# Three prompt tiles in one pass beside the first fifty pairs, the sample alone in a later pass

## The chip, the core and the metric

The kernel runs on one core of a Trainium2 chip. A core has five engines with a program each: TensorE (PE, with its weight loads shown apart as PEld), VectorE (DVE), ScalarE (ACT), GpSimd (POOL) and SyncE (SP), which here issues the plain transfers; POOL issues the gathers. All transfers share 16 DMA engines. The metric is the device time of one execution in microseconds, lower is better.

## What is computed

One layer of a transformer trunk, for a prompt of 512 rows (four tiles of 128 rows, t = 0 to 3) and for 8 sample rows (t = 4, `SAMPLE`), width 1024, all in fp32. Cut to what matters here:

```python
def trunk_layer(h, pos, s0, nsa_fn, mk, mv, lw):
    hn = rms_norm(h, g_mix)
    rq, rk, rv, rg, nq, ck, cv, sk, sv, wk, wv, gates = mixer_projections(hn, pos, w_in)
    ...                                                   # retention and sparse attention
    h = h + mixer_output(...)                             # cat (1024 wide) @ w_out
    h = h + mem_attend(rms_norm(h, g_mem), mk, mv, w_mq, w_mo)
    h = h + peer_ffn(rms_norm(h, g_ffn), p_wq, p_keys, p_u, p_v)

def peer_ffn(hn, wq, subkeys, u, v):                      # per row, 8 heads
    q = (xc @ wq)...; s = q . subkeys                     # key scores
    ...                                                   # top 16 of 16 x 16 candidates per head
    act = gelu(einsum('cd,chkd->chk', xc, u[expert]))
    return einsum('chk,chkd->cd', g * act, v[expert])
```

For each of 512 rows, 8 heads pick 16 experts; the row of `peer_uv` of each picked expert (u and v side by side, 2048 words, 8 KB) is gathered from memory.

## The kernel before

Everything that comes ahead of the expert stage (projections, both kinds of attention of the prompt, the output, memory attention and expert queries of tile 0) takes the first 530 us or so and is not touched. The rest is one long loop over 260 **pairs** (`PAIRS`): 32 tile-heads (`n` = 8 t + head) with 8 pairs each, and 4 pairs for the sample near the end. A pair p handles two expert slots: POOL gathers two blocks of 128 rows x 2048 words (1 MB each) into a ring of `RING` = 7 buffers; DVE forms one dot product per row and block (L2544); ACT and DVE make the gelu and the coefficients; PE multiplies them into the sum of the tile (`prompt_rows`, L1548, 16 matmuls), and its last matmul frees the two ring buffers. POOL issues the gather of ring block r only when block r - 7 was freed. At the second pair of each new tile (pairs 65, 129, 193) DVE adds the finished sum to `h` (`add_sum`, L2600) before PE may begin the next one.

All other work is written as **background**: on PE, ACT and DVE a generator yields step numbers, and step k runs on each engine with pair k (`advance`). On PE step k stands between the matmuls of pair k - 1 and those of pair k, so it stands in the way of pair k if it is long. What sets the order is thus these hand-written numbers.

A background pass over a group of tiles has these parts: output (`output_piece`, L1149: `cat` @ `w_out`, two 512-column halves, each in two parts of 4 matmuls), the norm and its transposes (`transpose_rows`, L915), memory queries (`memory_query`, L1163: 4 groups of 8 matmuls, as many columns as the group has rows), memory units (`unit_steps`: scores L1172, transposed weights L1191, values L1181; 4 per tile), memory output (`memory_output`, L1201: 2 groups of 4 matmuls per tile), expert queries (`expert_query`, L1214: 8 groups of 8 matmuls, again as many columns as rows) and key scores (`key_scores_of`, L1228). Before, the passes were:

- `front`, tile 0, ahead of the loop;
- `mid`, tiles 1 and 2 (256 rows), steps 0 to 45;
- `back`, tile 3 and the sample (136 rows), from step `BACK_OUT` = 131 to about 172;
- `tail`, the rest of the sample's pass (memory keys from step 173, its own memory output, expert queries with 8 columns).

Between them, steps 46 to 126 hold the sample's sparse attention and retention (`SAMPLE_AT`, `KEYS_AT`, `VALUES_AT`, `STATE_AT`). The weights of each pass are loaded by SP into two banks of 2 MB each (`load_half`, L745; the lists `LOADS` say which load comes how-manieth into which bank), each load after the last use of what stood there; a 1024-column matrix needs both banks. Tile t's heads are routed one tile-head ahead of their gathers, so the key scores of tile 1 are wanted by pair 48, those of tile 3 by pair 176, those of the sample by pair 224.

Of the kernel before, what the change touches and what calls it, by code (L numbers as in the profile page):

```python
# [107 lines left out]
HNS_AT = SAMPLE_ROWS + 18  # L108
# [34 lines left out]
def trunk_kernel(nc, a, c, out):  # L143

    with ExitStack() as ctx:
# [165 lines left out]
        key_scores |= {(3, four): base.part(NT * D_IN + (3 + four) * D, D) for four in range(2)}  # L311
# [45 lines left out]
        class Group:  # L357
# [16 lines left out]
            def out_index(self, t, half):  # L374
                if self.home is None:
                    return 2 * t + half
                return 2 * self.tiles[0] + 2 * half + self.tiles.index(t)
# [50 lines left out]
        mid.hnT = base.part(XW - KC * mid.width, KC * mid.width).take(KC, mid.width)  # L428
        mid.catT = {t: mid.hnT[:, :, mid.at[t]:mid.at[t] + P] for t in mid.tiles}
        mid.qT_m = ar.take(HM, mid.width)  # L430
        mid.oT_m = ar.take(HM, mid.width)
        mid.hn = {t: cat[:, t, :] for t in mid.tiles}
# [9 lines left out]
        back.m_probs = ar.take(3, NMEM)  # L442
        back.m_probsT = ar.take(2, NMEM)
        back.hn = {t: hn3[:, t, :] for t in back.tiles}
        tail.hnT, tail.qT_p, tail.oT_m, tail.hn = back.hnT, back.qT_p, back.oT_m, back.hn
# [149 lines left out]
        class Order:  # L595
# [5 lines left out]
            def __call__(self, ins):  # L601
# [17 lines left out]
        tail.mo_in = load_in(tail.home[1], "last mo")  # L619
        tail.wq_in = [load_in(r, "last wq") for r in tail.home]  # L620
# [17 lines left out]


# [10 lines left out]
        def _(sp):  # L650
# [118 lines left out]
            sp.wait_ge(mo_done, 6)  # L769
            load_half(mid.home[1], wq[:, :, halves[1]])  # L770

            sp.wait_ge(ps_done, 4 * 3)
# [29 lines left out]
            sp.wait_ge(out_done, 2 * PT)  # L802
# [94 lines left out]
        def _(pe):  # L897
# [403 lines left out]
            def output_steps(grp, at):  # L1301
                order = [(t, half, part) for half in range(2) for t in grp.tiles for part in range(2)]
                for i, (t, half, part) in enumerate(order):
                    yield max(at + i, 0)
                    if grp is back and i == 1:
                        cat_transposes(SAMPLE)
# [1473 lines left out]
```

## Time and profile before

| | |
|---|---|
| time, median of 3 runs | 2049.16 us (2046.89 to 2050.1) |
| the profiled execution's own time | 2048.12 us |
| span of the profile (first to last instruction) | 2046.3 us |
| the loop, first to last pair (541.5 to 2027.6 us) | 1486.1 us |
| bytes by DMA, whole execution | 661.02 MB |
| busy share of the span | PE 67%, PEld 30%, DVE 63%, ACT 20%, POOL 32% |
| mean granted TensorE clock | 0.725 |

The page's slices divide the span in 40 stretches of 51.2 us. A digit is a busy share in tenths. The loop fills slices 10 to 39. An engine's busy share says little about what ends a stage; the DMA row and the GB/s row beside it say in which slices the 16 DMA engines were full. In the trace a fp32 matmul stands as two instructions, so `prompt_rows` is 32 there and a group of 8 matmuls is 16.

### The profile page before, as it was taken

The page shows a single profiled execution, that of the slowest core. Times are in us where ns is not written, and L with a number is a line of the kernel's source. Part 1 is how long each engine was busy: PE and PEld are TensorE (multiplying, and loading weights), DVE is VectorE, ACT ScalarE, POOL GpSimd, SP SyncE. Part 2 cuts the span into 40 slices and gives each one's busy share as a digit, 9 for nine tenths or more (in the row PEclk, how much of TensorE's full clock was granted, in tenths as well). Part 3 has the DMA queues.
Part 4 walks back from the last instruction along what each step waited for, and adds up shares of the span by engine and source line. Part 5 has one row for each costly group of instructions (what it writes and reads, how often), then busy time and mean ns, then how long its engine had stood idle before and what let it go on. Part 6 is the DMA issues. An engine that isn't in the chain of part 4 may idle for free. (4 is left out here: it accounts for less than half of the span.)

```text
span 2046.3 us, 32633 instructions
## 1 busy us (share of the span) xinstructions
PE 1369.4 (67%) x12543; PEld 622.2 (30%) x12543; DVE 1296.1 (63%) x4087; ACT 413.4 (20%) x1262; POOL 657.9 (32%) x560
## 2 busy tenths in 40 slices
PE   7999898887955775357556442755565648577652
PEld 3444765545522242012121110222242214241100
DVE  2301146731677877686776688777767676679756
ACT  3011254632121221012101101021211100211101
POOL 0000000000234444746543344334444433344441
PEclk9999878999976877568656655766687855655565
DMA  8221540064699999989999998999999989999996
GB/s 252 82 82 59 149 156 1 14 216 174 249 416 413 400 415 403 405 363 412 416 409 409 366 401 323 404 415 414 414 412 411 407 349 415 414 406 416 409 402 249
DMA packets 132466, 661.02 MB, mean 323 GB/s; under 512 B 24840, under 2 KB 32296, under 8 KB 65008
## 3 DMA queue, kind: packets, MB, share of 16 engines
q0 software_dynamic: 78016, 562.07, 67.7%
q1 hardware_dynamic: 54200, 96.74, 13.8%
q8 instruction: 100, 1.64, 0.3%
q14 instruction: 54, 0.44, 0.1%
q10 hardware_dynamic: 96, 0.13, 0.0%
HBM read 652.75 MB, written 10.33 MB: 324 GB/s over the span
## 5 line engine op out<-in xcount | busy, mean ns | idle before, releaser
L883 POOL DMA_INDIRECT arena<-in_peer_uv,expert x512 | 610.9, 1193 | 1093.1 <-PE row_sum L1548 711.4
L2544 DVE CUSTOM_DVE_ANT_0 arena<-arena 128x1024 f32<-128x1024 f32 x520 | 637.8, 1227 | 371.5 <-DMA arena<-in_peer_uv,expert 362.8
L1548 PE MATMUL row_sum<-arena 32*32 32x512 f32 x8192 | 446.3, 909 | 591.0 <-DVE arena L2580 561.0
L1548 PEld LDWEIGHTS row_sum<-arena 32*32 32x32 f32 x8192 | 70.3, 125 | 802.1 <-DVE arena L2580 766.7
L1761 ACT ACTIVATE arena<-arena 128x2 f32<-128x2 f32 x260 | 53.3, 205 | 1110.6 <-DVE arena L2544 1110.5
L937 PE MATMUL bank<-arena 128*128 128x512 f32 (+2 forms) x288 | 101.1, 578 | 0.0
L937 PE MATMUL row_sum<-arena 128*128 128x512 f32 (+3 forms) x272 | 96.8, 559 | 0.0
L1214 PEld LDWEIGHTS bank<-arena 128*128 128x128 f32 x448 | 81.4, 254 | 34.7 <-issue 30.8
L1214 PE MATMUL bank<-arena 128*128 128x128 f32 (+2 forms) x448 | 90.4, 358 | 1.5 <-ACT arena L1604 0.8
L1149 PE MATMUL bank<-arena 128*128 128x512 f32 (+1 forms) x160 | 76.6, 628 | 0.7 <-issue 0.7
L1764 ACT ACTIVATE arena<-arena 128x2 f32<-128x2 f32 x260 | 53.3, 205 | 106.2 <-DVE arena L2550 106.1
L858 POOL DMA_INDIRECT arena<-in_cache_cmp_k,blk_idx x2 | 2.0, 1002 | 198.6 <-PE bank L937 198.6
L2563 DVE TENSOR_TENSOR arena<-arena 128x64 f32<-128x64 f32 x256 | 57.6, 225 | 7.3 <-DVE arena L2553 0.2
L937 PEld LDWEIGHTS bank<-arena 128*128 128x128 f32 (+1 forms) x288 | 44.0, 169 | 54.6 <-issue 53.1
L937 PEld LDWEIGHTS row_sum<-arena 128*128 128x128 f32 (+1 forms) x272 | 43.0, 171 | 51.8 <-issue 50.1
L2580 DVE SCALAR_TENSOR_TENSOR arena<-arena 128x64 f32<-128x64 f32 x256 | 56.6, 221 | 0.1
L2550 DVE SCALAR_TENSOR_TENSOR arena<-arena 128x2 f32<-128x2 f32 x260 | 40.6, 156 | 9.1 <-ACT arena L1761 6.0
L1995 DVE TENSOR_TENSOR arena<-arena 128x256 f32<-128x256 f32 (+5 forms) x20 | 6.4, 320 | 61.3 <-ACT arena L1625 61.1
L2544 DVE DVE_READ_ACCUMULATOR2_ANT arena<- 128x1 f32 x520 | 42.6, 82 | 0.0
L1149 PEld LDWEIGHTS bank<-arena 128*128 128x128 f32 (+1 forms) x160 | 27.6, 180 | 48.3 <-issue 48.3
L1666 ACT ACTIVATE arena<-arena 128x128 f32<-128x128 f32 (+3 forms) x64 | 35.4, 555 | 33.4 <-DVE arena L2095 33.3
L2553 DVE TENSOR_TENSOR arena<-arena 128x2 f32<-128x2 f32 x260 | 40.2, 154 | 0.0
(322 smaller groups left out, 1962.2 us busy)
## 6 DMA issues: line engine op xcount, KB each, us to landing
arena<-in_peer_wq SPq DMA_DIRECT2D x8, 2048.0 KB, 28.8
arena<-in_w_in SPq DMA_DIRECT2D x6, 2048.0 KB, 7.9
arena<-in_w_mo SPq DMA_DIRECT2D x4, 2048.0 KB, 19.6
arena<-in_w_out SPq DMA_DIRECT2D x4, 2048.0 KB, 16.1
arena<-in_peer_uv,expert POOLq DMA_INDIRECT x512, 10.4
arena<-in_w_mq SPq DMA_DIRECT2D x3, 2048.0 KB, 29.0
arena<-in_w_out SPq DMA_DIRECT2D x8, 512.0 KB, 14.1
arena<-in_cache_mem_k SPq DMA_DIRECT2D x2, 2048.0 KB, 19.9
```

The lines of the kernel that those rows point to most:

```text
L883: pool.indirect_dma_start(out=ring[k], out_offset=None, in_=a["peer_uv"], in_offset=bass.IndirectOffsetOnAxis(ap=idx, axis=0)).then_inc(ro ...
L937: ins = pe.matmul(bank[at:at + R, 0:w], hnT[:, k, t * P:t * P + R], w_last[:, k, :] if last else w_buf[:, i % 2, k, 0:w], start=(k < step) ...
L1149: ins = pe.matmul(banks[b][0:R, :], grp.catT[t][:, k, 0:R], grp.w_out(k, half), start=(k == 0), stop=(k == KC - 1))
L1214: ins = pe.matmul(bank[:, 0:cols.stop - cols.start], grp.wq(k, hh), grp.hnT[:, k, cols], start=(k == 0), stop=(k == KC - 1))
L1548: ins = pe.matmul(row_sum[y][o * QUARTER:(o + 1) * QUARTER, cols], spread[tokens, p % SPREADS, y, :], ring[k][tokens, D + half * 512:D + ( ...
L1761: act.activation(gelu_w[:, c0:c0 + 2], act_p[:, c0:c0 + 2], ACT.Square, scale=GELU_A ** 0.5).then_inc(act_squared, 1)
L1764: act.activation(gelu_w[:, c0:c0 + 2], gelu_w[:, c0:c0 + 2], ACT.Tanh, scale=GELU_B).then_inc(gelu_tanh, 1)
L2544: return dve.tensor_tensor_reduce(out=ring[k][:, 0:D], in0=ring[k][:, 0:D], in1=other, scale=1.0, scalar=0.0, op0=ALU.mult, op1=ALU.add, a ...
L2550: stt(out=gelu_w[:, cols], in0=gelu_w[:, cols], scalar=1.0, in1=act_p[:, cols], op0=ALU.add, op1=ALU.mult).then_inc(gelu_in, 1)
L2553: gate_mark(tt(gated_x[:, cols], act_p[:, cols], half_gate[:, cols], ALU.mult))
L2563: gate_mark(tt(gated_spread[:, p % 2], ident4.unsqueeze(1).broadcast_to((P, 2, QUARTER)), gated_x[:, pair_cols(n, x)].unsqueeze(2).broadca ...
L2580: ins = stt(out=spread[:, p % SPREADS], in0=gelu_w[:, cols].unsqueeze(2).broadcast_to((P, 2, QUARTER)), scalar=1.0, in1=gated_spread[:, p ...
```

## The change

`mid` takes tiles 1, 2 and 3 (384 rows) in one pass, steps 0 to 49; `back` is the sample alone (8 rows), from `BACK_OUT` = 135; `tail` is gone and its parts belong to `back`. The output parts of `mid` come three in two steps, its memory units four in three steps, and the memory output of its tiles at steps 24, 28 and 31 lies among the units (`merged`). Everything of the sample between steps 46 and 131 moves by 2 to 4 steps later, and its memory keys begin at 150 where it was 173. Loads: one load of `w_mo` and two halves of `wq` go, so bank 0 has 8 loads where it had 9, bank 1 has 9 where it had 11. Some buffers get other places in SBUF; the arithmetic is the same.

```diff
-SAMPLE_AT = 46
-PAGES_AT = 51
-KEYS_AT, VALUES_AT, KIND_DONE = (61, 97), (83, 110), (93, 116)
-STATE_AT = 117
-BACK_OUT = 131
-MEM_KEYS_AT = 173
+MID_UNITS = 18
+MID_ROWS = {1: 24, 2: 28, 3: 31}
+MID_QUERIES = 37
+SAMPLE_AT = 50
+PAGES_AT = 53
+KEYS_AT, VALUES_AT, KIND_DONE = (65, 101), (87, 114), (97, 120)
+STATE_AT = 121
+BACK_OUT = 135
+MEM_KEYS_AT = BACK_OUT + 15
 MEM_VALUES_AT = MEM_KEYS_AT + 22
...
-        mid = Group(2, (1, 2), 2, (0, 1))
-        back = Group(3, (3, SAMPLE), 2, (1, 0))
-        tail = Group(4, (3, SAMPLE), 2, (0, 1))
+        mid = Group(2, (1, 2, 3), 2, (0, 1))
+        back = Group(3, (SAMPLE,), 2, (1, 0))
...
-        LOADS = [["mid out", "mid mq", "mid wq", "back out", "back mo", "back wq", "keys", "values", "last wq"],
-                 ["front mo", "mid out", "mid mo", "mid wq", "back out", "back mq", "back wq", "keys", "values",
-                  "last mo", "last wq"]]
+        LOADS = [["mid out", "mid mq", "mid wq", "back out", "keys", "values", "back mo", "back wq"],
+                 ["front mo", "mid out", "mid mo", "mid wq", "back out", "back mq", "keys", "values", "back wq"]]
...
+        def unit_at(at, i):
+            return at + 3 * i // 4
+
+        def out_parts(grp, at):
+            order = [(t, half, part) for half in range(2) for t in grp.tiles for part in range(2)]
+            return [(at + (2 * i // 3 if grp is mid else i), *what) for i, what in enumerate(order)]
...
-            sp.wait_ge(out_done, 4)
+            sp.wait_ge(out_done, 2 + 3)
             load_half(mid.home[0], w_mq)
-            sp.wait_ge(out_done, 6)
+            sp.wait_ge(out_done, 2 + 6)
             load_half(mid.home[1], w_mo_rows)
...
-            sp.wait_ge(out_done, 2 * NT)
-            load_half(back.home[1], w_mo_rows)
-            sp.wait_ge(qm_done, 3 * HM)
-            load_half(back.home[0], wq[:, :, halves[0]])
-            sp.wait_ge(mo_done, 2 * PT)
-            load_half(back.home[1], wq[:, :, halves[1]])
...
-                yield from output_steps(mid, -2)
-                yield from unit_steps(mid, 15, mid.tiles)
-                yield from row_steps(mid, 27, mid.tiles)
-                yield from expert_steps(mid, 35, mid.tiles)
+                yield from output_steps(mid, 0)
+                yield from merged(unit_steps(mid, MID_UNITS, mid.tiles), *[row_steps(mid, t, at) for t, at in MID_ROWS.items()])
+                yield from expert_steps(mid, MID_QUERIES)
...
-                yield BACK_OUT - 3
-                cat_transposes(3)
+                yield BACK_OUT - 1
+                cat_transposes(SAMPLE)
                 yield from output_steps(back, BACK_OUT)
-                yield from unit_steps(back, BACK_OUT + 17, (3,))
-                yield from row_steps(back, BACK_OUT + 25, (3,))
-                yield from expert_steps(back, BACK_OUT + 31, (3,))
```

PE's program where the loop begins, before: L1136 is the transposes of `cat`, L1149 the output parts of `mid`, L1548 the 16 matmuls of one pair.

```order
L1136 MATMUL bank<-arena 128x128 x16
L1149 MATMUL bank<-arena 128x512 x12
L1548 MATMUL row_sum<-arena 32x512 x16
L1149 MATMUL bank<-arena 128x512 x4
L1548 MATMUL row_sum<-arena 32x512 x16
```

The same place after the change (L1145, L1158 and L1545 are the same three lines of code).

```order
L1145 MATMUL bank<-arena 128x128 x24
L1158 MATMUL bank<-arena 128x512 x8
L1545 MATMUL row_sum<-arena 32x512 x16
L1158 MATMUL bank<-arena 128x512 x4
L1545 MATMUL row_sum<-arena 32x512 x16
L1158 MATMUL bank<-arena 128x512 x8
```

Two tiles had 8 parts, of which three stood ahead of the first pair and one between pairs after that; three tiles have 12, in turn two and one between pairs, to step 7.

PE's program where the expert queries of `mid` begin, before: L915 is the last transposes of the norm, L1214 one group of expert queries.

```order
L915 MATMUL bank<-arena 128x128 x8
L1548 MATMUL row_sum<-arena 32x512 x16
L1214 MATMUL bank<-arena 128x256 x8
L1548 MATMUL row_sum<-arena 32x512 x16
L1214 MATMUL bank<-arena 128x256 x8
```

And after (L924, L1545 and L1223 are these lines).

```order
L924 MATMUL bank<-arena 128x128 x8
L1545 MATMUL row_sum<-arena 32x512 x16
L1223 MATMUL bank<-arena 128x384 x8
L1545 MATMUL row_sum<-arena 32x512 x16
L1223 MATMUL bank<-arena 128x384 x8
```

The places between pairs are as many as before, 8, and each group is half as wide again; the memory queries (4 groups) differ in the same way.

SP's queue from the second half of the late `w_out` load on, before, with what each issue waits for.

```order
L745 DMA arena<-in_w_out 128x8x512 [waits s_stored]
L745 DMA arena<-in_w_mq 128x8x512 [waits out_done]
L745 DMA arena<-in_w_mo 128x4x1024 [waits out_done]
L745 DMA arena<-in_peer_wq 128x8x512 [waits qm_done]
L745 DMA arena<-in_peer_wq 128x8x512 [waits mo_done]
L815 DMA arena<-in_cache_mem_k 128x4x1024 [waits qp_done] x2
L815 DMA arena<-in_cache_mem_v 128x4x1024 [waits m_keyT_done] x2
L745 DMA arena<-in_w_mo 128x4x1024 [waits m_oT_done]
L745 DMA arena<-in_peer_wq 128x8x512 [waits m_oT_done]
```

And after.

```order
L761 DMA arena<-in_w_out 128x8x512 [waits s_stored]
L761 DMA arena<-in_w_mq 128x8x512 [waits out_done]
L824 DMA arena<-in_cache_mem_k 128x4x1024 [waits out_done]
L824 DMA arena<-in_cache_mem_k 128x4x1024 [waits qm_done]
L824 DMA arena<-in_cache_mem_v 128x4x1024 [waits m_keyT_done] x2
L761 DMA arena<-in_w_mo 128x4x1024 [waits m_oT_done]
L761 DMA arena<-in_peer_wq 128x8x512 [waits m_oT_done]
```

Three loads of 2 MB are gone between the query weights and the cached keys, and the keys wait for earlier work.

## Rows read from the trace of the kernel before

**Rows 1.** Page, part 2: the span in 40 equal slices.

```profile
DMA  8221540064699999989999998999999989999996
GB/s 252 82 82 59 149 156 1 14 216 174 249 416 413 400 415 403 405 363 412 416 409 409 366 401 323 404 415 414 414 412 411 407 349 415 414 406 416 409 402 249
```

**Rows 2.** Windows: stretch and length, busy us by engine, PEclk, DMA share, GB/s.

```profile
541.50:2027.60 1486.10, 883.50 (x10170) 343.27 (x10168) 1100.76 (x3521) 242.48 (x859) 646.80 (x545) 0.65 1.00 401
...
693.00:720.00 27.00, 21.70 (x192) 7.47 (x192) 22.66 (x70) 6.15 (x17) 11.34 (x10) 0.90 1.00 392
747.00:787.00 40.00, 34.02 (x366) 21.82 (x366) 30.34 (x102) 5.53 (x26) 19.63 (x16) 0.99 1.01 416
895.00:922.00 27.00, 15.55 (x192) 5.60 (x176) 24.85 (x71) 5.16 (x16) 11.65 (x10) 0.75 0.79 314
1205.00:1268.00 63.00, 20.23 (x320) 2.89 (x320) 57.41 (x140) 5.47 (x22) 28.70 (x20) 0.50 0.89 328
1281.00:1297.00 16.00, 4.72 (x71) 1.64 (x69) 15.74 (x44) 1.79 (x6) 4.61 (x4) 0.50 0.98 379
1310.00:1560.00 250.00, 155.50 (x1743) 68.92 (x1742) 180.12 (x586) 49.97 (x165) 100.03 (x87) 0.72 1.01 413
```

**Rows 3.** DMA issues: queue, operation, count, KB each, median us from issue to landing.

```profile
arena<-in_peer_wq SPq DMA_DIRECT2D x8, 2048.0 KB, 28.8
...
arena<-in_w_mo SPq DMA_DIRECT2D x4, 2048.0 KB, 19.6
...
sc_cat<-arena SPq DMA_DIRECT2D x2, 16.0 KB, 20.5
```

**Rows 4.** The gathers' line, time from issue to landing.

```profile
DMA to landing us min/median/max: 6.6/10.4/17.9
```

**Rows 5.** PE in order of time, expert queries: start, us, instructions [idle before].

```profile
744.71 1.15 PE L1548 MATMUL row_sum<-arena 32*32 32x512 f32 x32
745.79 3.72 PE L1214 MATMUL bank<-arena 128*128 128x256 f32 x16
749.52 1.15 PE L1548 MATMUL row_sum<-arena 32*32 32x512 f32 x32
...
754.52 1.15 PE L1548 MATMUL row_sum<-arena 32*32 32x512 f32 x32 [0.19 <-DVE arena L2580]
```

**Rows 6.** PE in order of time: 128 columns (ahead of the loop), 512 columns (memory output).

```profile
515.27 3.74 PE L1214 MATMUL row_sum<-arena 128*128 128x128 f32 x32
...
694.73 5.08 PE L1201 MATMUL bank<-arena 128*128 128x512 f32 x8
...
700.81 3.70 PE L1201 MATMUL bank<-arena 128*128 128x512 f32 x8
```

**Rows 7.** PE in order of time, the loop's first output parts and pairs.

```profile
555.03 1.15 PE L1548 MATMUL row_sum<-arena 32*32 32x512 f32 x32
...
587.77 1.63 PE L1548 MATMUL row_sum<-arena 32*32 32x512 f32 x32 [2.95 <-DVE arena L2580]
```

**Rows 8.** PE in order of time, one pair and one memory unit.

```profile
662.10 1.15 PE L1548 MATMUL row_sum<-arena 32*32 32x512 f32 x32 [1.35 <-DVE arena L2580]
663.19 0.70 PE L1172 MATMUL bank<-arena 128*128 128x256 f32 x2
663.73 0.38 PE L1191 MATMUL bank<-arena 128*128 128x128 f32 x2
663.94 0.61 PE L1181 MATMUL bank<-arena 128*128 128x128 f32 x4
```

**Rows 9.** DVE in order of time, the sum of tile 0 at pair 65.

```profile
903.04 7.72 DVE L2600 TENSOR_TENSOR arena<-arena,row_sum 128x512 f32<-128x512 f32 x11
```

**Rows 10.** SP's issues in order of time, at the end of the sample's retention.

```profile
1256.66 0.61 SPq L745 DMA_DIRECT2D arena<-in_w_out  x1
1270.42 0.47 SPq L794 DMA_DIRECT2D sc_cat<-arena  x1
...
1292.14 0.31 SPq L797 DMA_DIRECT2D arena<-sc_cat  x1
```

More of the change, by code:

```diff
@@ L310, in trunk_kernel @@
         key_scores |= {(2, 0): base.part(XW - D, D), (2, 1): base.part(NT * D_IN + 2 * D, D)}
-        key_scores |= {(3, four): base.part(NT * D_IN + (3 + four) * D, D) for four in range(2)}
+        key_scores |= {(3, 0): base.part(NT * D_IN + 3 * D, D), (3, 1): base.part(r2 + 4 * D, D)}
         key_scores |= {(SAMPLE, four): base.part(AREA2 + four * D, D) for four in range(2)}
@@ L441, in trunk_kernel @@
         back.oT_m = ar.take(HM, back.width)
[L442 to L445, printed above, removed]
+        back.hn = {SAMPLE: cat[:, SAMPLE, :]}
         ar = base.part(AREA2, AREA2W)
@@ L634, in trunk_kernel, with merged, scores_at @@
         N_SROWS = 5 + 4 + 1
+        def merged(*chains):
+            at = [next(chain) for chain in chains]
+            while min(at) < STEPS_DONE:
+                k = at.index(min(at))
+                yield at[k]
+                at[k] = next(chains[k], STEPS_DONE)
+        def unit_at(at, i):
[3 more added lines that the diff above has]
+            return [(at + (2 * i // 3 if grp is mid else i), *what) for i, what in enumerate(order)]
+        def scores_at(grp, at):
+            return [(at + H + 1 + i + (four if i == 2 else 0), t, four) for i, t in enumerate(grp.tiles) for four in range(2)]
         def advance(steps, last):
@@ L1301, in output_steps @@
             def output_steps(grp, at):
[L1302 to L1306, printed above, removed]
+                for when, t, half, part in out_parts(grp, at):
+                    yield max(when, 0)
                     output_piece(grp, t, half, part)
+                done = at + (8 if grp is mid else 7)
                 for i, t in enumerate(grp.tiles):
-                    yield at + 9 + 2 * i
+                    yield done + 2 * i
                     transpose_rows(grp.hn[t][0:rows_of(t)], rows_of(t))
                 for hh in range(HM):
-                    yield at + 12 + hh
+                    yield done + 2 * len(grp.tiles) + hh
                     memory_query(grp, hh)
@@ L1514, in background @@
                     b, half = divmod(i, 2)
-                    pe.matmul(claim(half)[:, :], row_of[0:DB, b, :], tail.hn[SAMPLE][0:DB, half * 512:(half + 1) * 512],
+                    pe.matmul(claim(half)[:, :], row_of[0:DB, b, :], back.hn[SAMPLE][0:DB, half * 512:(half + 1) * 512],
                               start=True, stop=True).then_inc(hns_done, 1)
@@ L2245, in output_steps @@
             def output_steps(grp, at):
-                for i in range(4):
-                    half, y = divmod(i, 2)
-                    t = grp.tiles[y]
-                    yield at + 2 * i + 2
-                    residual(grp, out_done, out_added, t, half, grp.out_index(t, half))
-                    if i == 3:
-                        tile_norm(grp, grp.tiles[0], MEM)
-                yield at + 10
-                tile_norm(grp, grp.tiles[1], MEM)
+                pieces = [(t, half) for half in range(2) for t in grp.tiles]
+                adds_at, norms_at = ((1, 3, 4, 5, 7, 8), (7, 9, 11)) if grp is mid else ((2, 4), (6,))
+                todo = sorted([(when, 0, i) for i, when in enumerate(adds_at)] + [(when, 1, i) for i, when in enumerate(norms_at)])
+                for when, which, i in todo:
+                    yield at + when
+                    if which:
+                        tile_norm(grp, grp.tiles[i], MEM)
+                    else:
+                        t, half = pieces[i]
+                        residual(grp, out_done, out_added, t, half, grp.out_index(t, half))
             def unit_steps(grp, at, tiles):
@@ L2396, in background @@
                 mem_norm(back, PT * HM, ms_probs[0:32, :])
-                yield from row_steps(tail, SAMPLE_ROWS, (SAMPLE,))
+                yield from row_steps(back, SAMPLE, SAMPLE_ROWS)
                 yield STEPS_DONE
```

180 lines of the change are left out of this document (77 added, 103 removed).

## The prediction

> **What bounds the kernel now.** I read the page's slices first, then windows, then single engines. In the slices of the loop the DMA row stands at 9 nearly throughout and the GB/s row near 410, with dips at 363, 366, 323 and 349 [rows 1]. Over the whole loop 401 GB/s are moved [rows 2]: 1486.1 us x 0.401 = 596 MB. At the 413 to 416 GB/s of its undisturbed stretches (1310 to 1560 us, 747 to 787 us) this would take 1433 to 1443 us, so the DMA engines bound the loop, and 43 to 53 us of it are time in which they ran short of work. That gives a simple account: the time changes by the bytes that go, divided by about 413 GB/s, plus whatever DMA time is newly lost. A pair's 2 x 1 MB (2.10 MB) set the pace of 5.0 us that two successive pairs show (749.52 to 754.52) [rows 5].
>
> When does the DMA lose time? When the ring of seven runs dry because rows are freed late. The clearest case is the sum of tile 0: DVE is taken for 7.72 us [rows 9], and from 895 to 922 us 314 GB/s pass where 413 could [rows 2], which is 27 x (1 - 314/413) = 6.5 us lost. So a delay of about 7.7 us costs nearly all of itself; the ring absorbs about 1 us. Gathers take 10.4 us from issue to landing in the median and 6.6 at the least [rows 4], so at the very best 3.8 us could be absorbed. I take 1 us for each stretch of delay and keep 3.8 as the other end.
>
> **The change part by part.**
>
> Bytes. Three loads of 2048 KB go (one `w_mo`, two halves of `wq`), all from the pass at 131 to 172 [rows 3]. There the DMA was full (413 GB/s, share 1.01, over 250 us) [rows 2], so each was paid in full, even though it stood beside PE work: 3 x 2.097 MB / 0.413 = **-15.2 us**. What PE did there for tile 3 was hidden and gains nothing by going; an engine that waits for data is not made faster.
>
> Expert queries, steps 37 to 44. Between two pairs PE runs one group. With 256 columns a group takes 3.72 us, and from one pair's matmuls to the next, with no idle time, it is 749.52 - 744.71 = 4.81 us [rows 5]: just under the pace of 5.0. What is 384 wide doesn't stand in the trace. Its neighbours: 3.74 us for 32 instructions of 128 columns (117 ns), 3.72 for 16 of 256 (232 ns), 3.70 for 8 of 512 (463 ns) [rows 5, 6]. That is 0.91 ns per column throughout, so 384 columns are 348 ns, a group is 16 x 0.348 = 5.57 us, and a pair 4.81 + 1.85 = 6.66 us. Bounds: 3.72 (as 256) and 7.4 (as 512); I take the line through the three, since it passes all of them. Over eight pairs this is 8 x 1.66 = 13.3 us beyond the DMA's pace; less 1 us for the ring and some 1 us in which the second half of `wq` (issued at step 32, 28.8 us to landing [rows 3]) is still under way, **+11.5 us**. Nothing else is to be loaded there. Ends: 9 (3.8 absorbed) and 14 (a first group as slow as the 5.08 against 3.70 us [rows 6], in a stretch with a granted clock of 0.90 [rows 2]).
>
> The Trainium skill speaks against this reckoning, and for the change. "TensorE: Matmul & The Clock Gate", Part 2 (What happens when you issue a matmul), keeps the weight load apart from the matmul so that one load serves many moving columns; wider groups would then cost less per column. The three rows show no such saving at 128 to 512 columns. By that rule, carried so far that 384 columns cost what 256 did, this term and the next would be 0; it is a rival below.
>
> Memory queries, steps 14 to 17: the same widths, four groups, 4 x 1.66 = 6.6, less 1: **+5.5 us** (3 to 7). The first half of `wq` is issued only when the last of these queries is done, so it can't fill the gap.
>
> Output parts, steps 0 to 7. Twelve parts at 3.70 us (4 matmuls of 512 columns, the shape of [rows 6]) and eight pairs at about 1.1 make 53 us of PE in a row, from about 535 to 590 us. Pair 2 starts its matmuls at 555.0 and pair 7 at 587.8 now [rows 7]; by the new order they start near 558.7 and 591. The load of `w_mq` waits for 5 pieces instead of 4 and that of `w_mo` for step 7 (about 591 us). So pair 7 is 3 us late and a load of 5 us is still to come that was almost in before. In between, the DMA has some of the other load to do. **+4 us** (2 to 8).
>
> Memory units and memory output, steps 18 to 32. A unit is 0.70 + 0.38 + 0.61 us at most, 1.35 net of overlap, beside 1.0 for the pair [rows 8]. Steps 24 and 25 hold 3 units and 2 outputs of 3.70: 13.5 us for two pairs, 3.5 over the pace; steps 28 and 29 about 12, 2 over. Less 1 each: 3.5. Before, four outputs in a row cost about 27 x (1 - 392/413) = 1.4 us at 693 to 720 us [rows 2], which goes. Net **+1.5 us** (0 to 5). DVE gets a third more norms and maxima per pair here, and PE's second unit of a step waits for ACT and DVE within the pair. I let the slack of 1 us hide it.
>
> The sample's retention, now steps 121 to 130. DVE is the bound there (57.4 of 63 us busy, 328 GB/s) [rows 2], and moves unchanged, but its end now meets the sum of tile 1 at pair 129, which doesn't move. Before, that sum cost little, as 379 GB/s at 1281 to 1297 us show: the load of `w_out`, issued at 1256.66 and under way there, filled the gap [rows 2, 10]. After the change that load and the 1 MB store of the state are issued when step 128 ends, just ahead of the sum, and 3 MB are 7.5 us, as long as the sum. **0 us** (-2 to +3). Without this cover it would be 6.5.
>
> Queues. SP's order is unchanged but for the missing loads, and the cached keys, now behind step 138 and the last memory query (147), are wanted at 150 and 158; a 2 MB load lands in 20 to 29 us [rows 3], four pairs to six. POOL passes the same gathers, 2 to 4 pairs later. ACT copies 384 columns instead of 256 and has room.
>
> Sum: -15.2 + 11.5 + 5.5 + 4 + 1.5 + 0 = **+7.3 us**. On the profiled execution's 2048.1 this is 2055.4; the median of the runs lies 1 us higher, so 2056.4, and I say 2056. With all low ends -15.2 + 14 - 2 = -3 (2046), with all high ends -15.2 + 37 = +22 (2071).
>
> **Rivals.**
>
> 1. *The ring absorbs more.* If each of the four stretches is eased by 3.8 us instead of 1, 11 of the 22.5 us go and -4 is left: 2045 to 2049. For it: gathers land in 6.6 us at the least. Against it: the sum at pair 65 shows hardly any absorption.
> 2. *Wide groups are cheap*: PE is held by something per matmul and not per column, and 384 columns take about the 3.72 us that 256 do. The two query terms fall away: -15.2 + 4 + 1.5 = -9.7, so 2039 to 2040, faster. It decides from a group time below about 4.0 us, which keeps the pair at 5.0. Against it: three shapes on one line. The rule of the Trainium skill named above would end here.
> 3. *The sample's rows come late.* The two stores of `sc_cat` took 1270.4 to 1292.1 us [rows 10], and PE wants them back at step 132 before, six steps after they were ready, at 134 now, four steps after. If they again take 20 us and the load back 8, PE stands still for 5 to 10 us at step 134 and the ring with it: about 6 more, 2062. For it: the 20.5 us in the median [rows 3]. Against it: in the new order `w_out` was issued some 17 us earlier and may be in by then, by my reckoning of the sum and two pairs.
> 4. *The passes don't run at one group per pair*, since DVE paces the doubled unit steps (four of them) or PE waits inside them: 1.5 us each, 2062 as well.
>
> **How the numbers follow.** Forecast (2051 to 2064): 0.50. Rival 1: 0.24. Rival 2: 0.12. Rivals 3 and 4: 0.14 together. 0.2% is 4 us, about what a measurement of this kernel can tell from no change: faster is below 2045, slower above 2053.3. Of the forecast's chance some 0.07 lies below 2053.3; rival 1 is nearly all "same". So faster 0.13, same 0.29, slower 0.58. The range leaves out rival 2 and the outermost of 4: 2043 to 2066. The forecast's own range is 2051 to 2064.
>
> **What would show it.** In the changed kernel's trace: 16 instructions of 128x384 in 5.6 us and pairs 6.6 us apart at steps 37 to 44, with the DMA near 320 GB/s; the same at 14 to 17; three loads fewer and 6.3 MB less in the page's total, with pairs at 5.0 us from 140 on; step 134 without a long PE wait. The prediction is wrong if GB/s stays near 413 at the expert queries, or if a dip appears around pairs 128 to 138 that wasn't there.

## The result and the profile after

The kernel got a little slower: 2058.97 us in the median of 8 runs (2053.83 to 2064.63) against 2048.03 us (2041.2 to 2051.49), a ratio of 1.0061 with a 95% interval of 1.0041 to 1.0081. That is +10.9 us; +8 was forecast (2056), and the time lies in its range (2051 to 2064). The profiled execution took 2056.55 us.

The page of the kernel after, to be held against [rows 1]: the 13th to the 16th slice (382, 369, 399 and 307 GB/s, where 413, 400, 415 and 403 stood) are where most of it was lost, and the line of the packets gives its bytes, 6.30 MB less than the 661.02 MB of before. Three loads of 2048 KB are gone from the DMA issues, as [rows 3] said they would be.

```profile
DMA  8222440065699998998999999999999999999996
GB/s 251 82 82 77 131 154 1 14 215 184 260 410 382 369 399 307 406 413 360 415 415 407 404 378 352 363 412 396 414 417 407 413 392 371 418 418 410 408 402 238
DMA packets 129857, 654.72 MB, mean 319 GB/s; under 512 B 24792, under 2 KB 32248, under 8 KB 62400
...
arena<-in_peer_wq SPq DMA_DIRECT2D x6, 2048.0 KB, 25.7
...
arena<-in_w_mo SPq DMA_DIRECT2D x3, 2048.0 KB, 19.3
```

The account of the prediction can now be made stage by stage. I cut both loops at the same pairs and read windows (columns as in [rows 2]). The full rate is taken as 416 GB/s, that of before's quiet stretches, and **lost time** is the length of a stretch times (1 - GB/s / 416). First the kernel before, pairs 0 to 8, 13 to 24, 24 to 33, 37 to 51, 112 to 138, and the whole loop:

```profile
541.40:591.50 50.10, 32.61 (x309) 11.31 (x307) 41.77 (x146) 10.96 (x29) 16.85 (x16) 0.87 1.02 413
617.70:679.10 61.40, 34.22 (x414) 13.90 (x413) 47.80 (x166) 12.54 (x53) 26.09 (x23) 0.71 1.01 412
679.10:728.30 49.20, 34.63 (x344) 13.26 (x342) 39.27 (x133) 12.53 (x36) 20.11 (x19) 0.78 1.01 401
751.80:826.00 74.20, 48.12 (x607) 25.84 (x605) 56.55 (x191) 12.31 (x48) 37.01 (x32) 0.80 1.01 401
...
1181.60:1344.10 162.50, 81.51 (x971) 21.70 (x971) 133.90 (x386) 15.37 (x66) 67.38 (x54) 0.62 0.96 378
...
541.40:2027.60 1486.20, 883.60 (x10170) 343.30 (x10168) 1100.86 (x3524) 242.52 (x859) 646.80 (x545) 0.65 1.00 401
```

And the same pairs of the kernel after:

```profile
538.50:588.00 49.50, 46.14 (x337) 16.93 (x338) 41.98 (x146) 7.38 (x23) 16.95 (x14) 0.97 0.98 388
618.30:684.00 65.70, 47.44 (x459) 22.93 (x460) 47.10 (x162) 13.83 (x53) 24.18 (x23) 0.88 0.98 390
684.00:737.00 53.00, 43.07 (x400) 19.61 (x400) 44.09 (x149) 19.17 (x57) 21.66 (x18) 0.95 0.93 356
761.30:846.20 84.90, 69.21 (x672) 34.65 (x672) 55.67 (x188) 16.80 (x52) 33.67 (x30) 0.90 0.91 347
...
1202.40:1365.40 163.00, 73.07 (x1019) 18.77 (x1004) 133.47 (x387) 14.67 (x65) 68.62 (x55) 0.55 0.96 377
...
538.50:2036.00 1497.50, 892.72 (x10037) 321.16 (x10037) 1100.80 (x3524) 242.82 (x849) 645.05 (x545) 0.63 0.99 394
```

| pairs: work of the background | lost before, us | lost after, us | more | forecast |
|---|---|---|---|---|
| 0-8: output parts | 0.4 | 3.3 | +3.0 | +4 |
| 13-24: memory queries and what follows | 0.6 | 4.1 | +3.5 | +5.5 |
| 24-33: memory units and outputs | 1.8 | 7.6 | +5.9 | +1.5 |
| 37-51: expert queries, key scores | 2.7 | 14.1 | +11.4 | +11.5 |
| 112-138: retention, sum of tile 1, sample's rows | 14.8 | 15.3 | +0.4 | 0 |
| whole loop | 53.6 | 79.2 | +25.6 | +22.5 |

The loop moved 596.0 MB before (1486.2 x 0.401) and 590.0 after (1497.5 x 0.394), 6.0 MB less or 14.4 us. So the loop is 25.6 - 14.4 = 11.2 us longer, 11.3 by its ends. That the two agree is arithmetic and no test, since lost time is made from the same lengths and rates (and whole GB/s leave that of the whole loop open by 1.8 us either way). What tests the account is the single stages and the runs below.

The traced executions differ by 8.4 us and not by 11.3, because the loop began 2.9 us earlier in the one after. That is no gain of the change: in the traces of the kernels with three tiles in one pass the loop begins anywhere between 538.4 and 544.9 us. Stages differ between executions too: in the runs below that leave them alone, pairs 0 to 8 lost 2.9 to 4.7 us and pairs 24 to 33 lost 6.8 to 9.3.

The largest item in PE's order of time, expert queries of the kernel after, against [rows 5]:

```profile
763.47 7.35 PE L1223 MATMUL bank<-arena 128*128 128x384 f32 x16 [2.77 <-ACT arena L1601]
770.75 1.14 PE L1545 MATMUL row_sum<-arena 32*32 32x512 f32 x32
771.82 5.44 PE L1223 MATMUL bank<-arena 128*128 128x384 f32 x16
777.19 1.14 PE L1545 MATMUL row_sum<-arena 32*32 32x512 f32 x32
778.26 5.44 PE L1223 MATMUL bank<-arena 128*128 128x384 f32 x16
783.63 1.14 PE L1545 MATMUL row_sum<-arena 32*32 32x512 f32 x32
```

Between pairs PE has no gap any more: 783.63 - 777.19 = 6.44 us from pair to pair, where the DMA needs 5.0. The group takes 5.44 us (340 ns for each of 16 instructions); 5.57 was reckoned.

The first group is another matter. From the pair ahead of it to the pair behind it 12.07 us pass (758.68 to 770.75), since PE first waits 2.77 us for ACT's copy of the last transposed rows (L1601), and that stands in ACT's program behind the gelu of pair 37:

```profile
758.68 2.02 PE L1545 MATMUL row_sum<-arena 32*32 32x512 f32 x32 [2.60 <-DVE arena L2559]
...
761.34 0.21 ACT L1758 ACTIVATE arena<-arena 128x2 f32<-128x2 f32 x1 [5.25 <-DVE arena L2523]
...
762.26 1.07 ACT L1601 ACTIVATE arena<-bank 128x512 f32<-128x512 f32 x2
```

In the kernel before, PE did not wait there:

```profile
740.24 4.53 PE L1214 MATMUL bank<-arena 128*128 128x256 f32 x16
```

The step numbers say why: the copy now has step 31 + 6 = 37, the step of the first query group itself; before it had 34, and the queries began at 35. No term of the prediction has this wait.

SP's issues at the sum of tile 1, against [rows 10]:

```profile
1298.76 0.50 SPq L807 DMA_DIRECT2D out_s_state<-arena  x1
1299.30 0.71 SPq L761 DMA_DIRECT2D arena<-in_w_out  x1
1316.11 0.47 SPq L810 DMA_DIRECT2D sc_cat<-arena  x1
...
1324.36 0.31 SPq L813 DMA_DIRECT2D arena<-sc_cat  x1
```

Store and load are issued just ahead of the sum (DVE begins it at 1299.90), as the prediction had it; and the sample's rows are stored and asked back within 8.2 us instead of the 21.7 of [rows 10]. PE transposes them at 1338.35 us, right behind the matmuls of a pair and without a wait, which ends rival 3.

### The profile page after: what moved, and what is told of

It is laid out like the page before. It is cut to its first block and busy times, and to the rows that moved or that the text cites. A ratio compares the mean times of both kernels' runs of the same rounds, so it can differ in the third digit from the quotient of the medians.

```text
span 2054.7 us, 32364 instructions
## 1 busy us (share of the span) xinstructions
PE 1374.6 (67%) x12415; PEld 598.0 (29%) x12415; DVE 1296.1 (63%) x4087; ACT 414.4 (20%) x1254; POOL 656.2 (32%) x560
## 5 line engine op out<-in xcount | busy, mean ns | idle before, releaser
L1545 PE MATMUL row_sum<-arena 32*32 32x512 f32 x8192 | 458.2, 934 | 588.3 <-DVE arena L2559 557.8
L1545 PEld LDWEIGHTS row_sum<-arena 32*32 32x32 f32 x8192 | 70.7, 127 | 830.7 <-DVE arena L2559 781.9
L1223 PE MATMUL bank<-arena 128*128 128x8 f32 (+2 forms) x320 | 84.2, 414 | 4.2 <-ACT arena L1601 3.5
L1158 PE MATMUL bank<-arena 128*128 128x512 f32 (+1 forms) x160 | 73.9, 612 | 0.9 <-issue 0.9
L1223 PEld LDWEIGHTS bank<-arena 128*128 128x128 f32 x320 | 62.2, 260 | 41.7 <-issue 21.6
L946 PEld LDWEIGHTS bank<-arena 128*128 128x128 f32 (+1 forms) x288 | 43.9, 169 | 54.2 <-issue 52.7
L1210 PE MATMUL bank<-arena 128*128 128x512 f32 (+1 forms) x80 | 41.3, 666 | 3.3 <-issue 2.4
L1172 PE MATMUL bank<-arena 128*128 128x8 f32 (+2 forms) x160 | 40.4, 400 | 1.1 <-ACT arena L1601 1.1
## 6 DMA issues: line engine op xcount, KB each, us to landing
arena<-in_peer_uv,expert POOLq DMA_INDIRECT x512, 10.1
```

Of the source, the lines that this page charges most:

```text
L946: ins = pe.matmul(bank[at:at + R, 0:w], hnT[:, k, t * P:t * P + R], w_last[:, k, :] if last else w_buf[:, i % 2, k, 0:w], start=(k < step) ...
L1158: ins = pe.matmul(banks[b][0:R, :], grp.catT[t][:, k, 0:R], grp.w_out(k, half), start=(k == 0), stop=(k == KC - 1))
L1210: ins = pe.matmul(bank[0:R, :], grp.oT_m[:, hh, at:at + R], grp.w_mo()[:, hh, half * 512:(half + 1) * 512], start=(hh == 0), stop=(hh == H ...
L1223: ins = pe.matmul(bank[:, 0:cols.stop - cols.start], grp.wq(k, hh), grp.hnT[:, k, cols], start=(k == 0), stop=(k == KC - 1))
L1545: ins = pe.matmul(row_sum[y][o * QUARTER:(o + 1) * QUARTER, cols], spread[tokens, p % SPREADS, y, :], ring[k][tokens, D + half * 512:D + ( ...
```

## The experiments

All were run with the kernel before beside them; ratios are to it. Where a difference to the kernel after is given, it is a difference of two ratios times 2048 us and uncertain by some 5 us, so the lost time in the trace of the stage concerned decides. Each kernel has one traced execution, and it need not be a typical one: that with narrow expert queries took 2057.32 us, the longest of its twelve.

**Is it the width?** The queries of tile 3 were left out, once in the expert stage and once in the memory stage. The edit is of the same kind in both helpers; that of the expert queries is

```diff
-                    ins = pe.matmul(bank[:, 0:cols.stop - cols.start], grp.wq(k, hh), grp.hnT[:, k, cols],
+                    n_cols = min(cols.stop - cols.start, 256)
+                    ins = pe.matmul(bank[:, 0:n_cols], grp.wq(k, hh), grp.hnT[:, k, 0:n_cols],
```

> The changed kernel, but the expert queries of tiles 1, 2 and 3 take only the first 256 of their 384 columns; the queries of tile 3 are left out. Nothing else moves. Theory (PE's group of 384 columns is longer than what a pair's transfers leave, and the ring runs dry): the pairs of steps 37 to 44 go back from 6.5 to 7.7 us to about 5.0, the 11.9 us of DMA time lost there fall to about 1, and the time falls by 10 to 11 us, from 2059 to about 2048. Rival (the stretch is slow for another reason, such as late rows or the load of the second half of wq): nothing changes, 2059. Second rival (what is won here is given back at the next stretch that waits for a fixed time): part of it, 2053 or so.

> The changed kernel, but the memory queries of tiles 1, 2 and 3 take only the first 256 of their 384 columns; those of tile 3 are left out. Theory (the same as for the expert queries): the DMA time lost from pair 13 to pair 24 falls from about 4.0 to about 1 us; the time falls by about 3 us, to 2056. By the prediction's own term it would be 5.5 us, 2053.5. Rival (the loss there comes from the load of w_mq or from the sequence after it, not from the width): nothing changes, 2059.

With narrow expert queries: 2051.5 us, ratio 1.0024 (1.0013 to 1.0036), 7.6 us less than after. With narrow memory queries: 2056.93 us, 1.0049 (1.0031 to 1.0067), 2.5 us less. Windows of the two: pairs 37 to 51 of the first, 13 to 24 of the second.

```profile
771.00:846.10 75.10, 58.96 (x672) 37.15 (x672) 55.67 (x189) 16.38 (x52) 32.01 (x29) 0.84 0.97 391
```

```profile
618.70:680.00 61.30, 46.72 (x466) 25.35 (x466) 47.35 (x162) 13.67 (x53) 25.89 (x23) 0.75 1.02 415
```

The lost time falls from 14.1 to 4.5 us, and from 4.1 to 0.1. So the third tile's columns are the whole loss of the memory stage and 9.6 of the 14.1 us of the expert stage. There 4.5 us stay, where about 1 was expected (2.7 were lost in the kernel before). PE's first rows show what narrow groups leave as it was:

```profile
773.20 6.71 PE L1224 MATMUL bank<-arena 128*128 128x256 f32 x16 [4.14 <-ACT arena L1602]
779.84 1.14 PE L1546 MATMUL row_sum<-arena 32*32 32x512 f32 x32
780.91 3.72 PE L1224 MATMUL bank<-arena 128*128 128x256 f32 x16
```

PE waits 4.14 us for ACT's copy, and then the first group takes 6.71 us, the second 3.72. The granted clock was 0.57 from 775 to 780 us and 1.00 right behind. Once the ring has run dry there, pairs of 4.72 us (779.84 to 784.56) gain on a DMA pace of 5.0 hardly anything. How much of the 4.5 us is the wait and how much the slow group, no run separates: none moves the copy alone.

**Are the bytes paid?** Four loads of 1.57 MB that nothing uses were put back:

```diff
...
+                if piece:
+                    sp.wait_ge(extra_in, 16 * piece)
+                sp.dma_start(extra, wq[:, 0:3, :]).then_inc(extra_in, 16)
...
```

> The changed kernel with four loads of 1.57 MB added to SP's queue, one behind each piece of the cached keys and values (steps 138 to 166), into a free part of SBUF that nothing reads: 6.29 MB, as much as the change took away. Theory (there the DMA is full, so bytes are paid by their time): 6.29 MB / 0.416 = 15.1 us more, 2074. Rival (the bytes taken away were not on the path, since PE or DVE held those pairs): 2059 to 2062. Price of the prediction: 15.2 us.

2078.24 us, 1.0145 (1.0126 to 1.0164): 17 us more than after, with an uncertainty that holds the 15.1. The stage shows it without other changes: pairs 160 to 172 took 65.3 us at 416 GB/s in the kernel after, and here, 9.2 us longer,

```profile
1509.00:1583.50 74.50, 34.09 (x437) 9.94 (x436) 48.18 (x167) 12.82 (x40) 25.66 (x23) 0.66 1.01 414
```

The DMA is full in both, so bytes are paid in full there, and the saving of the change is of the size forecast.

**Is PE the cause in the other two stages?** Output parts and memory outputs of tiles 1 to 3 at half their columns; the rest of those products is left out:

```diff
+                    w = 256 if grp is mid else 512
-                    ins = pe.matmul(banks[b][0:R, :], grp.catT[t][:, k, 0:R], grp.w_out(k, half),
+                    ins = pe.matmul(banks[b][0:R, 0:w], grp.catT[t][:, k, 0:R], grp.w_out(k, half)[:, 0:w],
...
```

> The changed kernel, but the output parts (steps 0 to 7) and the memory outputs (steps 24 to 32) of tiles 1, 2 and 3 multiply only 256 of each 512 columns; the other half of both products is left out. DVE's, ACT's and SP's work does not change. Theory (PE's work between two pairs is what runs the ring dry in both stages): the DMA time lost from pair 0 to 8 falls from 3.3 to 4.7 us to under 1, the 7 to 9 us lost from 24 to 33 to 2 to 3 (DVE's norms and sums remain); in all 8 to 10 us less, 2049 to 2051. Rival (DVE paces the stage with the memory units, with 5.0 to 5.7 us of work in some pairs): only the part from pair 0 to 8 goes, 2055.

2054.83 us, 1.0041 (1.0023 to 1.0058): only 4 us less, not 8 to 10. In the two stages (pairs 0 to 8, 24 to 33) the traces show

```profile
540.70:586.10 45.40, 33.39 (x341) 19.34 (x342) 41.77 (x145) 7.38 (x23) 16.86 (x15) 0.84 1.01 413
...
682.50:733.00 50.50, 36.73 (x398) 20.98 (x398) 44.17 (x152) 19.27 (x57) 21.73 (x18) 0.87 0.98 388
```

0.3 us lost instead of 3.3, and 3.4 instead of 7.6. So PE is the whole cause in the first stage and about half of it in the second (4.2 of 7.6 us, in a stage that differs by 2.5 us between executions). In what is left of the second, DVE was busy for 5.17 of the 5.2 us of one pair, and within steps 24 and 25 PE stood idle for ACT (1.11 and 0.46 us) and for DVE (0.76 us); that these are the next limit fits, but was not tried. Most of the gain of 7 us did not reach the whole: the traced loop is 1.3 us shorter than after (1496.2 us). Pairs 37 to 51, for one, lost 16.7 us here (87.0 us at 336 GB/s), where the other traces with the same queries and loads lost 14.1 to 14.8; why stays open.

**Does cover matter at the sum?** The first half of the sample's `w_out` was issued behind the load of its rows, and so behind the sum:

```diff
-            load_half(back.home[0], w_out[:, :, halves[0]])
             sp.wait_ge(s_cat_ready, 1)
...
+            load_half(back.home[0], w_out[:, :, halves[0]])
             sp.wait_ge(s_stored, 16)
```

> The changed kernel, but the first half of the sample's w_out (2 MB) is issued behind the load of the sample's rows (about 1324 us) and no longer at 1299 us, ahead of the sum of tile 1 at pair 129. Theory (the prediction's cover: load and store stand in the DMA queues while DVE is taken by the retention and the sum, so they cost nothing there): without the cover the DMA time lost from pair 124 to 130 rises from 10.4 to about 15 us, the load is paid behind pair 130, and the time rises by about 5 us, to 2064. Rival (the load was not needed as cover, because the engines had the gathers of the ring to do or had to wait anyway): no change, 2059. Second rival (the load comes too late for the sample's output parts at step 135 and PE stands still there): more than 5 us.

2072.24 us, 1.0131 (1.0115 to 1.0146), 14 us more. Pairs 124 to 130 of the kernel after, and of this one:

```profile
1268.40:1314.50 46.10, 12.24 (x208) 1.77 (x192) 45.32 (x110) 4.24 (x16) 17.49 (x12) 0.50 0.88 322
```

```profile
1276.60:1322.60 46.00, 12.15 (x208) 1.76 (x192) 45.22 (x108) 4.24 (x16) 17.46 (x12) 0.50 0.76 277
```

The stretch is as long (DVE paces it), but 10.4 us lost became 15.4: the 5.0 us of the load that stood there for nothing. Behind that the second rival shows: the load landed late and PE stood still for it at the output parts,

```profile
1362.81 5.38 PE L1158 MATMUL bank<-arena 128*8 128x512 f32 x8 [10.50 <-DMA arena<-in_w_out]
```

Pairs 130 to 138 lost 4.0 us (53.9 us at 385 GB/s), after 1.7 (50.9 at 402). The two stretches make 7.3 us, in a traced loop that is 9.3 us longer (1506.8); the rest of the 14 is within the uncertainty of that difference and is not placed.

**Can loads be moved into the dry stretches?** Three waits of SP were made longer (nothing is left out):

```diff
             sp.wait_ge(out_done, 2 + 6)
+            sp.wait_ge(hnT_done, 24)
             load_half(mid.home[1], w_mo_rows)
             sp.wait_ge(qm_done, 2 * HM)
+            sp.wait_ge(mo_done, 2 + 1)
             load_half(mid.home[0], wq[:, :, halves[0]])
             sp.wait_ge(mo_done, 2 + 6)
+            sp.wait_ge(hnT_done, 30)
             load_half(mid.home[1], wq[:, :, halves[1]])
```

> The changed kernel with nothing left out; only the places of three loads of tiles 1 to 3 change. SP waits longer before w_mo (until the last rows of the memory norms are transposed, step 12), before the first half of wq (until the first memory output, step 24) and before the second half (until the last rows of the expert norms are transposed, step 36). Theory (DMA time is lost only where PE holds the pairs and no other load is under way; a load of 2 MB put there is free, and the place that it leaves gains its 5.0 us): w_mo gives back the 3.4 us lost at the memory queries, the first half of wq up to 5 of the 5.8 us lost at steps 24 to 30, the second half 5 of the 11.9 us lost at 37 to 44: 10 to 13 us, 2046 to 2049, level with the kernel before. Rival (in those stretches the load takes its time from the gathers, and pairs there become longer by the load's 5 us): no change, 2059. Second rival (the loads now come too late for steps 24, 37 and 41): PE stands still there and it is slower than 2059.

2051.74 us, 1.0019 (1.0005 to 1.0034): 8.6 us less than after, short of the 10 to 13. Pairs 13 to 24, 24 to 33 and 37 to 51 lose 0.7, 5.2 and 10.9 us (4.1, 7.6, 14.1 after):

```profile
617.10:679.00 61.90, 48.42 (x459) 22.56 (x460) 46.92 (x164) 13.53 (x53) 23.64 (x23) 0.87 1.01 411
679.00:734.70 55.70, 46.15 (x406) 21.10 (x405) 44.29 (x148) 19.29 (x57) 21.57 (x19) 0.89 0.96 377
...
754.70:842.20 87.50, 70.22 (x672) 35.14 (x672) 55.50 (x187) 16.94 (x52) 32.57 (x30) 0.90 0.94 364
```

The load at step 12 does all that was expected of it, the one at step 24 gives 2.4. The last one, 5.0 us worth, gives 3.2: its bytes come at the head of the stretch, where PE waited 3.30 us for ACT's copy and the first group of queries took 8.16 us, and behind it the long pairs go on without a load.

**Can PE's work be spread instead?** Tiles 1 and 2 make their queries in 256 columns, one group per pair and two steps earlier, and tile 3 in 128 columns, two groups per pair, behind them; then, in a second kernel, the first half of `wq` is loaded late as well. The heart of the first edit, without its banks and semaphores:

```diff
+        def query_plan(grp, at, n):
+            if grp is not mid:
+                return [(at + hh, 0, hh, slice(0, grp.width)) for hh in range(n)]
+            return ([(at + hh, 0, hh, slice(0, 2 * P)) for hh in range(n)]
+                    + [(at + n + hh // 2, 1, hh, slice(2 * P, 3 * P)) for hh in range(n)])
...
-MID_QUERIES = 37
+MID_QUERIES = 35
```

> The changed kernel with nothing left out; the queries of the three tiles are made in two widths. Memory: 256 columns (tiles 1 and 2) at steps 12 to 15, one group per pair, 128 columns (tile 3) two groups per pair at 16 and 17; experts: 256 columns at steps 35 to 42, 128 columns two per pair at 43 to 46. Theory (what costs is that a pair's PE work with 384 columns is 6.6 us where the DMA needs 5.0): every pair has then at most 4.9 us of PE work, so the 11.9 us lost from pair 37 to 45 fall to 1 to 4 (a first group at the half clock stays), the 4 us from 13 to 24 to about 1; the time falls by 10 to 13 us, to 2046 to 2049. Rival (three tiles in one pass cost PE time wherever it is put, since there are more groups and weight loads now): what is saved at 37 to 45 is lost elsewhere, 2055 to 2059.

> As the kernel with queries in two widths, and the first half of wq is loaded only when the first memory output is done (step 24; it is wanted at step 35). Theory (loads are free where PE holds the pairs): the 6 to 7 us lost at steps 24 to 33 fall by 3 to 4, so it is 3 to 4 us below the kernel with two widths: 2042 to 2046, a little faster than the kernel before. Rival (the load takes its time from the gathers there): level with the kernel with two widths.

2046.86 us, 1.0005 (0.9992 to 1.0018), and 2045.29 us, 0.999 (0.9976 to 1.0003): level with the kernel before, 11.5 and 14.5 us less than after. Pairs 37 to 51 of the first, 24 to 33 of the second:

```profile
761.90:833.80 71.90, 61.53 (x763) 42.07 (x761) 55.40 (x187) 16.46 (x60) 35.31 (x29) 0.93 1.00 405
```

```profile
681.80:737.70 55.90, 45.01 (x418) 20.51 (x403) 44.28 (x149) 19.44 (x57) 22.79 (x18) 0.91 0.99 384
```

14.1 us lost became 1.9, although PE has more instructions in them (763 for 672, with two of the groups already done ahead): what counts is the work between two pairs and not its sum. Not all of it need be the width: since tile 3's queries come last now, PE no longer waits for ACT's copy ahead of the first group either. The late load takes 24 to 33 from 9.3 us (of the first kernel) to 4.3; the 3 us between the two whole times are less than their uncertainty.

**Filling a gap that was there all along.** [Rows 9] is a sum with no load beside it. Ten gathers of the sample's pages were put where POOL waits for it:

```diff
-                    if 0 <= p - PAGES_AT < BG // 2:
+                    if 0 <= p - PAGES_AT < 3:
                         gather_pages(key_rows, "cache_slc_k", key_in[0], 2 * (p - PAGES_AT) + y)
+                    if (p, y) == (67, 0):
+                        for bg in range(6, BG):
+                            gather_pages(key_rows, "cache_slc_k", late_keys_in, bg)
...
```

> The changed kernel with nothing left out; ten of the sixteen gathers of the sample's pages (262 KB each) no longer stand at pairs 56 to 60 of POOL's program, where the DMA is full, but in a row behind its first gather for pair 67, where POOL waits 10 us for a row while DVE adds tile 0's sum. Theory (bytes that are queued when the ring is dry cost nothing, as the load and store at tile 1's sum showed; bytes elsewhere cost their time): 2.62 MB, 6.3 us, leave the full stretch and fill the 5.5 us lost at pairs 64 and 65 by 4 to 5.5 us; the time falls by as much, to about 2054. Rival (the pages stand in POOL's and the DMA's queues ahead of the rows that the sum lets free, and the ring starts again that much later): no change, 2059, or slower.

2057.71 us, 1.0051 (1.0033 to 1.007), which can't be told from the kernel after. Pairs 64 to 66 and 66 to 80 show both halves of it:

```profile
924.00:939.60 15.60, 5.46 (x90) 1.97 (x76) 15.34 (x43) 2.01 (x6) 11.89 (x11) 0.53 0.96 379
939.60:1022.90 83.30, 61.11 (x618) 21.14 (x620) 54.38 (x179) 21.36 (x60) 50.56 (x44) 0.74 0.98 398
```

Lost are 1.4 us in the first stretch (5.6 after, 268 GB/s), but 3.6 in the second (1.5 after). POOL takes 0.94 to 1.76 us for each of these gathers and 0.3 between them, so the ten held it from 927.15 to 942.67 us, beyond the sum, and the next rows were asked for late: the mechanism of the rival, at half its size.

**All together.** The split queries, the late `wq` and `w_mo`, the ten page gathers, and the sample's second half of `wq` at tile 2's sum, with its queries six steps later:

```diff
...
             sp.wait_ge(mo_done, 2 * NT)
+            sp.wait_ge(row_free[(2 * 190 + 1) % RING], (2 * 190 + 1) // RING + 1)
             load_half(back.home[1], wq[:, :, halves[1]])
...
-SAMPLE_QUERIES = SAMPLE_ROWS + 7
+SAMPLE_QUERIES = SAMPLE_ROWS + 13
```

> The kernel with queries in two widths and the late first half of wq, and three loads more at places where the ring is dry: w_mo when the memory norms are transposed (step 12), ten page gathers behind the first gather for pair 67 (tile 0's sum), and the sample's second half of wq when pair 190's rows are free (tile 2's sum at pair 193, its expert queries 6 steps later). Theory: 1 to 2 us at pairs 13 to 18, 4 to 5.5 at pairs 64 and 65, 4 to 5 at pair 193, less than the kernel with two widths and the late load: 2034 to 2037, faster than the kernel before by 0.5%. Rival (what is filled at one stage is lost behind it): 2045.

2032.56 us, 0.9926 (0.9907 to 0.9946): faster than both kernels, with nothing left out, and 13 us below the kernel with the late load. The load at pair 193 (pairs 192 to 196 here) does most of this last step, more than the 4 to 5 expected: 0.3 us lost where that kernel lost 8.1 (28.0 us at 296 GB/s) and the kernel after 7.1 (26.7 us at 306).

```profile
1660.40:1689.20 28.80, 12.22 (x162) 5.03 (x146) 23.23 (x71) 1.64 (x8) 8.72 (x8) 0.50 1.02 412
```

The rival shows as well. The ten gathers give 4.5 us at the sum and cost 2.1 behind it, much as in the run before this, and from pair 196 on 11.0 us are lost instead of 7.8 (327.4 us at 402 GB/s, 325.0 at 406). So the traced loop is 7.1 us shorter than that of the kernel with the late load (1474.7 against 1481.8), and not 13.

## Why the prediction came out

The account (bytes at the full rate, plus the DMA time newly lost) carried the forecast, and the runs bear it out for the bytes, the output parts and both kinds of queries. That the sum came within 3 us is partly luck: the memory queries were put 2 us and the output parts 1 us too high, the memory units 4.4 us too low, and the expert queries came out right by a working that did not happen.

- *Bytes, -15.2 us.* Right: 6.30 MB less, and as many put back cost 17 us, with 15.1 inside the uncertainty.
- *Expert queries, +11.5.* Right in size (+11.4) and in its main cause (narrow and split queries), but not in its working. Reckoned were eight pairs of 6.66 us, 13.3 us over the pace; measured were seven of 6.44, 10.1 over it, and ahead of them one slot of 12.07 us, 7.1 over, with PE's wait for ACT's copy, which no term had, and a slow first group, which only the upper end of 14 allowed for. The width alone is worth 9.6 us. The rule that the prediction drew from the Trainium skill, "TensorE: Matmul & The Clock Gate", Part 2 (What happens when you issue a matmul), that one weight load shared among many columns makes wider groups cheaper per column, shows here by some 2%: 340 ns at 384 columns against 232 at 256 [rows 5] are 0.89 and 0.91 ns per column. Rival 2 fell with it.
- *Memory queries, +5.5.* Too large; +3.5, inside its bounds of 3 to 7. Four groups of 5.44 us put the pairs 4 x 1.44 = 5.8 us over the pace, and 2.3 of these did not show as lost time, where 1 us was allowed for the ring.
- *Output parts, +4.* +3.0 in the profiled execution (2.5 to 4.3 with the other traces), all of it PE's.
- *Memory units and outputs, +1.5 (0 to 5).* This is the step that failed: +5.9, beyond its upper end. The prediction summed steps 24, 25, 28 and 29, took 1 us off for each stretch, and let "the slack of 1 us" hide DVE and the waits inside a step. Steps 24 and 25, behind which most of it is lost (115 GB/s from 692 to 697 us), were put at 13.5 us for two pairs; they took 16.5 (681.73 to 698.22):

```profile
681.73 1.85 PE L1545 MATMUL row_sum<-arena 32*32 32x512 f32 x32 [2.62 <-DVE arena L2559]
...
686.63 0.70 PE L1181 MATMUL bank<-arena 128*128 128x256 f32 x2 [0.82 <-ACT arena L1711]
...
694.62 3.67 PE L1210 MATMUL bank<-arena 128*128 128x512 f32 x8 [0.46 <-ACT arena L1718]
698.22 1.14 PE L1545 MATMUL row_sum<-arena 32*32 32x512 f32 x32
```

Each output took the 3.7 us reckoned. The 3 us more are the pair's matmuls (1.85 us for 1.0) and the first unit (2.3 for 1.35, from 683.52 us), in a stretch with a granted clock of 0.66 (682 to 687 us), and 1.3 us of waits for ACT. The run with half the columns shows that the outputs' width costs about 4.2 of the 7.6 us lost in the stage; 3.4 are left without it. So much of rival 4 (DVE or waits pace these steps, 6 us more) may have come true; which of the two, no run decides.
- *Retention and sum, 0.* +0.4. The dip moved, as the steps did: pairs 118 to 124 lost 10.5 us before and 2.6 after, 124 to 130 lost 4.3 and then 10.4. So a deeper dip does stand near pairs 128 to 138, where the prediction had named one as a sign against it, but the whole stretch lost hardly more than before. That the load cost nothing there is shown by taking it away: 5.0 us more are lost in that stretch (the store was not tried). The price "without this cover" (6.5) left out who waits for the load afterwards; the two stretches lost 7.3 us more, and the run cost 14 with an uncertainty of some 5.
- *Queues, 0.* The pairs from 142 to 150 lost 2.5 us in the profiled execution (47.5 us at 394 GB/s), which no term had. In the traces of the other ten kernels with three tiles in one pass they lost 0 to 1.2 us, so I count it to that execution and not to the change.

Rival 1 (the ring absorbs 3.8 us per stretch) fell by the sum of the four stages: 23.8 us more lost, where it had 11.5. Rival 3 fell by the rows of SP above.

## What to carry to other kernels

In a loop that the DMA bounds, cost a background step by the work that it puts between two iterations and not by its total: around the same queries the DMA lost 14 us with eight long groups and 2 with sixteen short ones. Count the waits inside a step as well, and look at which step the engine stands that hands it its data: a copy one step too late went unseen here. A transfer was free here only while the DMA engines had run out of others, so list the stretches where it is (a long sum, a dense group), and issue there what has to be loaded anyway; but see how long the issuing queue is held by it and who waits for what lands later. Merging passes to save weight loads pays by the bytes, and the saving is lost wherever the merged work is longer than the transfers of an iteration.

## What was not expected of the hardware

The first dense group behind a sparse stretch is slow. Ahead of the expert queries PE was busy for less than half of the time, and the granted clock stood at 0.50, the 1.2 GHz level; windows of the kernel after, up to the first groups:

```profile
755.00:760.00 5.00, 2.40 (x38) 0.97 (x36) 2.31 (x11) 0.60 (x4) 1.96 (x2) 0.50 1.03 416
760.00:765.00 5.00, 2.23 (x19) 0.95 (x4) 4.38 (x13) 1.39 (x4) 2.00 (x2) 0.50 1.01 419
765.00:770.00 5.00, 5.00 (x13) 2.75 (x12) 3.72 (x11) 0.41 (x2) 0.00 (x0) 0.76 1.00 416
770.00:775.00 5.00, 5.00 (x45) 2.39 (x44) 3.74 (x13) 0.91 (x3) 2.04 (x2) 1.00 0.37 100
```

The first group took 7.35 us here and 8.16 in the run with late loads, 5.44 each from the second on, at 1.00 (2.4 GHz). So it costs 2 to 3 us just where the ring has least to spare: with PE's wait for ACT ahead of it, the DMA falls to 100 GB/s in the next 5 us. The Trainium skill, "TensorE: Matmul & The Clock Gate", Part 1 (HAM oscillation — how this bites in real kernels), describes the same: PE waits between bursts of work, the clock falls back, and the next burst starts slow. The traces agree, with 2 to 3 us for each such start.
